# Expert weights by halves in transfers of 2 MB, and a first tile without combine rounds

### What is the reference?

```python
combine = jnp.einsum('nk,nke->ne', weights, jax.nn.one_hot(eid, N_EXPERTS))   # 2 experts per token
def chunk(args):
    tc, cc = args
    a = jnp.einsum('nd,edf->nef', tc, w_gate)      # w_gate, w_up: 32 x 2048 x 512
    u = jnp.einsum('nd,edf->nef', tc, w_up)
    act = jax.nn.silu(a) * u * cc[:, :, None]
    return jnp.einsum('nef,efd->nd', act, w_down)  # w_down: 32 x 512 x 2048
out = lax.map(chunk, ...)
```

### What does the change do?

Tiles 1 to 30 load gate and up weights by halves of the contraction: each of w0 to w3 takes one transfer of 2 MB (w0 and w1 gate and up of the first half, w2 and w3 of the second), and TensorE waits for both slots of a half and frees them together at its end. Tiles 0 and 31, and the overflow tiles, keep the quarters. Tile 0 has no combine rounds; semaphore counts are raised in their place and the memsets of their inputs are dropped. `turned_evac(0)` moves up in VectorE's routing, to before the expert plan is worked out.

```diff
+def tile_landed(slot, t, quarters):
+    base = landed(slot, "expert", 0) - 16
+    if not quarters:
+        return base + 16 * (t + 2)
+    return base + (32 if isinstance(t, int) and t == 0 else 32 * (t + 1) - 16 * (LAST - 1))
...
-            def load_in(n, e, t):
+            def load_in(n, e, t, quarters):
                 claim(f"w{n}", "expert", t)
+                if quarters:
+                    v = W[:, n, :].rearrange("p (g k f) -> p g k f", g=2, k=QC)
+                    for g, src in ((0, gate_v), (1, up_v)):
+                        sp.dma_start(v[:, g], src[e][:, n * QC:(n + 1) * QC, :]).then_inc(slot_in[f"w{n}"], 16)
+                    return
+                v = W[:, n, :].rearrange("p (k f) -> p k f", k=HC)
+                sp.dma_start(v, (gate_v, up_v)[n % 2][e][:, n // 2 * HC:(n // 2 + 1) * HC, :])\
+                    .then_inc(slot_in[f"w{n}"], 16)
...
-            with sp.Fori(FIXED, EXPERTS) as t:
+            with sp.Fori(FIXED, LAST) as t:
                 e = sp.value_load(plan_i[0:1, bass.ds(t, 1)], min_val=0, max_val=EXPERTS - 1)
                 load_expert(e, t)
+            e = sp.value_load(plan_i[0:1, LAST:EXPERTS], min_val=0, max_val=EXPERTS - 1)
+            load_expert(e, LAST, True)
...
-            pool.sem_inc(pt_ready, 1)
-            g.memset(m01[:, :].bitcast(F32), 0.0).then_inc(m01_ready, 1)
-            g.memset(yH[:, :].bitcast(F32), 0.0).then_inc(yH_ready, 1)
-            g.memset(yL[:, :].bitcast(F32), 0.0).then_inc(y_ready, 1)
+            for ready in (pt_ready, m01_ready, yH_ready, y_ready):
+                pool.sem_inc(ready, 1)
...
+            def products(t, ks, w):
+                return [mm(A0[g * TILE:(g + 1) * TILE, :], hsel[:, ks % HC, ks // HC, :], w[:, g],
+                           start=(ks == 0), stop=(ks == KC - 1), skip_group_check=True) for g in range(2)]
+            def by_quarters(t, older):
+                for n in range(4):
+                    pe.wait_ge(slot_in[f"w{n}"], tile_landed(f"w{n}", t, True))
+                    w = W[:, n, :].rearrange("p (g k f) -> p k g f", g=2, k=QC)
+                    for k in range(QC):
+                        gate, up = products(t, n * QC + k, w[:, k])
+                    up.then_inc(slot_free[f"w{n}"], 1)
+                    if n == 1 and older:
+                        combine_before(t)
+            def by_halves(t):
+                for half in range(2):
+                    for n in (2 * half, 2 * half + 1):
+                        pe.wait_ge(slot_in[f"w{n}"], tile_landed(f"w{n}", t, False))
+                    w = W[:, 2 * half:2 * half + 2, :].rearrange("p g (k f) -> p k g f", k=HC)
+                    for k in range(HC):
+                        gate, up = products(t, half * HC + k, w[:, k])
+                    gate.then_inc(slot_free[f"w{2 * half}"], 1)
+                    up.then_inc(slot_free[f"w{2 * half + 1}"], 1)
+                    if half == 0:
+                        combine_before(t)
...
-            with pe.Fori(0, EXPERTS - 1) as e:
+            tile(0, first=True)
+            pe.sem_inc(cmb_done, 8)
+            with pe.Fori(1, EXPERTS - 1) as e:
                 tile(e)
...
             gather_mask(0)
-            dve.sem_inc(add_done, 2)
+            dve.sem_inc(add_done, 10)
...
                     dve.wait_ge(free["A1"], before("A1", "expert") + 1)
+            turned_evac(0)
             link(v.tensor_tensor_scan(R("incl"), ones[:, 0:EXPERTS], R("ov"), 0.0, ALU.mult, ALU.add))
...
-                if not over:
+                if not (first or over):
                     dve.wait_ge(add_done, t * 8 + 2)
                     adds(t, ROUNDS)
...
-            turned_evac(0)
             dve.wait_ge(g2_in, 16 * 4)
-            tile(0)
+            tile(0, first=True)
```

More of the change, by code:

```diff
@@ L98 @@
 ]
-DMAS = {("gate", "w3"): 3, ("expert", "w0"): 2, ("expert", "w1"): 2, ("expert", "w2"): 2, ("expert", "w3"): 2}
+LAST = EXPERTS - 1
+DMAS = {("gate", "w3"): 3}
 BUFFERS = ("qs0", "qs1", "rel0", "rel1", "cg0", "cg1", "pb0", "pb1", "pb2", "pb3", "pT0", "pT1", "vst", "sg0", "sg1")
@@ L414, in _ @@
                         .then_inc(slot_in[f"w{3 - b}"], 16)
-            def load_in(n, e, t):
+            def load_in(n, e, t, quarters):
                 claim(f"w{n}", "expert", t)
-                v = W[:, n, :].rearrange("p (g k f) -> p g k f", g=2, k=QC)
-                for g, src in ((0, gate_v), (1, up_v)):
-                    sp.dma_start(v[:, g], src[e][:, n * QC:(n + 1) * QC, :]).then_inc(slot_in[f"w{n}"], 16)
+                if quarters:
[6 more added lines that the diff above has]
+                    .then_inc(slot_in[f"w{n}"], 16)
             def load_down(n, e, t):
@@ L425, in load_down, with load_expert @@
                              down_v[e][:, 2 * n:2 * n + 2, :]).then_inc(slot_in[f"w{4 + n}"], 16)
-            def load_expert(e, t):
+            def load_expert(e, t, quarters=False):
                 for n in range(4):
-                    load_in(n, e, t)
+                    load_in(n, e, t, quarters)
                 for n in range(2):
@@ L433, in _ @@
             for n in range(4):
-                load_in(n, 0, 0)
+                load_in(n, 0, 0, True)
             sp.wait_ge(full["T1"], before("T1", "shift"))
@@ L452, in _ @@
                     e = sp.value_load(plan_i[0:1, bass.ds(o + EXPERTS, 1)], min_val=0, max_val=EXPERTS - 1)
-                    load_expert(e, o + EXPERTS)
+                    load_expert(e, o + EXPERTS, True)
             for n in range(4):
@@ L1194, in own_combine, with combine_before, tile @@
                     combine(ENDS[r], r)
-            def tile(t, final=False, over=False):
+            def products(t, ks, w):
+                return [mm(A0[g * TILE:(g + 1) * TILE, :], hsel[:, ks % HC, ks // HC, :], w[:, g],
+                           start=(ks == 0), stop=(ks == KC - 1), skip_group_check=True) for g in range(2)]
+            def combine_before(t):
+                pe.wait_ge(pt_ready, t + 1)
+                pe.wait_ge(m01_ready, t + 1)
+                pe.wait_ge(y_ready, t + 1)
+                combine(ROUNDS[0], 0)
+                combine(ROUNDS[1], 1)
+            def by_quarters(t, older):
[18 more added lines that the diff above has]
+                        combine_before(t)
+            def tile(t, first=False, final=False, over=False):
                 if over:
@@ L1203, in tile @@
                 pe.wait_ge(gus_ready, t + 1)
[L1204 to L1219, removed]
-                if not over:
+                older = not (first or over)
+                if first or final:
+                    by_quarters(t, older)
+                else:
+                    by_halves(t)
+                if older:
                     for r in (2, 3):
@@ L1560, in _, with turned_evac @@
             dve.sem_inc(free["L0"], 1)
+            def turned_evac(t):
+                dve.wait_ge(turned_done, t + 1)
+                v.tensor_tensor(hsel, pairL[:, :].rearrange("p (c g s) -> p c g s", c=HC, g=2),
+                                b2c.rearrange("p (g c) -> p c g", g=2).unsqueeze(3).to_broadcast([P, HC, 2, TILE]),
+                                ALU.add).then_inc(hsel_ready, 1)
             def gather_mask(t):
```

### What does the profiler show before the change?

How to read it: one execution, slowest core, us unless ns; L and a number is a source line. 1 busy time by engine, 2 the same in 40 slices (tenths; PEclk the granted TensorE clock), 3 DMA queues, 4 the chain that set the end, 5 groups by cost and what they waited for, 6 DMA issues and landing times.

```text
span 1884.6 us, 26491 instructions
## 1 busy us (share of the span) xinstructions
PE 1760.4 (93%) x9905; PEld 1060.1 (56%) x9905; DVE 769.8 (41%) x1446; ACT 411.5 (22%) x614; POOL 253.8 (13%) x128
## 2 busy tenths in 40 slices
PE   4599999999999999899799999999999999999995
PEld 0178888888899999799333333333333333333332
DVE  1033586666435334544553333333333333333334
ACT  1001111112232232333121121122211222112121
POOL 1000000001554455475000000000000000000000
PEclk8898999999999999899899999999999999999997
DMA  9985487877557766997699999999999999999994
GB/s 398 412 267 171 134 278 257 271 239 247 179 187 245 249 210 218 289 328 280 262 376 423 425 423 424 426 421 426 423 425 425 422 426 422 425 423 425 424 424 201
DMA packets 231538, 627.96 MB, mean 333 GB/s; under 512 B 10684, under 2 KB 186836, under 8 KB 187604
## 3 DMA queue, kind: packets, MB, share of 16 engines
q1 hardware_dynamic: 229552, 621.97, 86.3%
q10 hardware_dynamic: 1956, 5.60, 0.9%
HBM read 622.82 MB, written 2.10 MB: 332 GB/s over the span
## 4 chain that ended last, share of the span: by engine, by line
PE 58%; DMA 35%; DVE 5%; issue 1%; SPq 1%; ACT 0%; DVEq 0%; ACTq 0%
DMA weight_slots<-in_w_e_up 28%; PE bank_A L840 12%; PE bank_A L1210 12%; DMA weight_slots<-in_w_ada 6%; PE bank_L L1026 5%; PE bank_T L1181 4%; PE bank_A L1042 3%; PE bank_A L1043 3%; PE bank_A L1044 3%; PE bank_L L1144 2%; DVE ada_acc L1296 2%; PE bank_OM L1072 1%; PE bank_A L1083 1%; PE bank_T L1083 1%; PE bank_A L1084 1%
## 5 line engine op out<-in xcount | busy, mean ns | idle before, releaser
L1210 PE MATMUL bank_A<-weight_slots,region_m 128*64 128x512 f32 x2048 | 458.4, 596 | 22.6 <-DMA weight_slots<-in_w_e_up 18.9
L1210 PEld LDWEIGHTS bank_A<-weight_slots,region_m 128*64 128x64 f32 x2048 | 142.5, 137 | 316.2 <-issue 275.1
L840 PE MATMUL bank_A<-region_a,weight_slots 128*128 128x256 f32 (+1 forms) x1344 | 283.2, 371 | 2.2 <-DVE region_a L1328 2.2
L840 PEld LDWEIGHTS bank_A<-region_a,weight_slots 128*128 128x128 f32 x1344 | 249.1, 192 | 33.4 <-issue 6.4
L1181 PE MATMUL bank_T<-weight_slots,region_m 128*64 128x512 f32 x1024 | 232.3, 595 | 1.9 <-DVE region_m L1752 1.9
L1724 DVE TENSOR_TENSOR x_resid<-x_resid,bank_OM 128x512 f32<-128x512 f32 x130 | 83.6, 684 | 295.1 <-PE bank_OM L1168 295.1
L1296 DVE SCALAR_TENSOR_TENSOR ada_acc<-weight_slots,c_T,ada_acc 128x256 f32<-128x256 f32 x360 | 188.8, 524 | 12.9
L508 POOL TENSOR_TENSOR weights_low<-weight_slots,weights_high 128x1024 fp32r<-128x1024 f32 x64 | 160.0, 2511 | 194.9 <-ACT weights_high L664 193.2
L1042 PE MATMUL bank_A<-h_high,weights_high 128*128 128x256 f32 x512 | 148.9, 291 | 3.9 <-DVE h_low L1480 3.9
L1181 PEld LDWEIGHTS bank_T<-weight_slots,region_m 128*64 128x64 f32 x1024 | 70.6, 137 | 134.7 <-issue 132.6
L1043 PE MATMUL bank_A<-h_low,weights_high 128*128 128x256 f32 x512 | 145.9, 285 | 0.0
(11 more groups left out here) (320 smaller groups left out, 1882.6 us busy)
## 6 DMA issues: line engine op xcount, KB each, us to landing
weight_slots<-in_w_e_gate SPq DMA_DIRECT2D x128, 1024.0 KB, 21.1
weight_slots<-in_w_e_up SPq DMA_DIRECT2D x128, 1024.0 KB, 23.2
weight_slots<-in_w_e_down SPq DMA_DIRECT2D x64, 2048.0 KB, 22.1
weight_slots<-in_w_ada SPq DMA_DIRECT2D x48, 2048.0 KB, 11.5
weight_slots<-in_w_in SPq DMA_DIRECT2D x38, 2048.0 KB, 13.6
weight_slots<-in_w_o SPq DMA_DIRECT2D x8, 2048.0 KB, 9.4
weight_slots<-in_w_a_up SPq DMA_DIRECT2D x16, 512.0 KB, 4.6
weight_slots<-in_w_b_out SPq DMA_DIRECT2D x8, 1024.0 KB, 8.3
```

The source lines that it names most:

```text
L840: last = mm(bank[name][:, t0:S], w[:, k, j * P:(j + 1) * P], hT[:, k, t0:], start=(k == 0), stop=(k == KC - 1))
L1210: last = mm(A0[g * TILE:(g + 1) * TILE, :], hsel[:, ks % HC, ks // HC, :], w[:, g, k, :], start=(ks == 0), stop=(ks == KC - 1), skip_group ...
```

### How fast was the old version?

| | us |
|---|---|
| time, median of 3 runs (range) | 1886.31 (1884.12 to 1887.27) |
| profiled execution, time | 1886.38 |
| profiled execution, span | 1884.6 |
| TensorE busy | 1760.4 (93%) |
| VectorE busy | 769.8 (41%) |
| ScalarE busy | 411.5 (22%) |
| weights' DMA queue q1, 621.97 MB, share of 16 DMA engines | 86.3% |

### What happened to the run time?

Run time went down by 0.8%.

| | before | after |
|---|---|---|
| time, median (range), 4 runs each | 1885.46 us (1884.12 to 1887.27) | 1871.20 us (1868.15 to 1872.57) |
| profiled execution, time | 1886.38 us | 1872.57 us |
| profiled execution, span | 1884.6 us | 1870.8 us |
| packets on queue q1 | 229552 | 212272 |

The ratio is 0.992, with a 95% interval of 0.9907 to 0.9933: 14.3 us faster, and outside the range of 1878.5 to 1888.5 us that was predicted. A packet is here a piece of a row that an engine moves in one go, of 8 KB before and 16 KB after for gate and up weights. Of the 17280 packets that are gone, 15360 are the larger rows (512 fewer in each of 30 tiles), and 1920 are the small packets under 512 B, 16 with each of the four transfers that a tile no longer makes.

The account below looks back on a forecast made before the run. The prediction took nearly the whole expert stage to be bound by the weight stream at 424 GB/s. Earlier start and later end summed to 1886.3 - 3.5 + 2.3 = 1885.1 us; it predicted 1885 us, range 1878.5 to 1888.5.

Parts of the forecast that it names:

- the transfers of 2 MB: Gate and up weight loads: larger transfers should do nothing for the stream's rate of 424 GB/s.
- the earlier start of the stream: Tile 0, the plan and the weight stream start about 3.5 us earlier, which moves the end.
- the window of 10 to 60 us: Kernel's first 50 us, nearly all 2 MB transfers, also ran at 424 GB/s; given as evidence of no rate gain.
- a stream 1% quicker: Strongest way to clearly faster: larger pieces speed the weight stream, 8 us off; chance 0.34 of over 0.2% faster.
- evicting tile 0's tokens at once: VectorE before tile 0: turned tokens, ready at 918.8 us, evicted then and not at 921.18 us, 2.3 us earlier.
- the rounds between its second and third quarter: Tile 0: two combine rounds, from 931.16 to 932.29 us, leave it, saving 1.1 us.
- rounds 2 and 3: Tile 0's combine rounds that hide behind an eviction, so they add nothing to the sum.
- The cost at the end: Tiles 30 and 31: a half leaves 7.2 us of products, a quarter 3.6 us; 3.6 less 1.3, 2.3 us later.
- The feared stall: First ten tiles: slots freed too late stop the stream some 0.5 us a tile, 1890 us; chance 0.13 of over 0.2% slower.

### Why was the prediction wrong?

**The main cause of the outcome is a faster weight stream, from larger packets.** The prediction took the transfers of 2 MB to be worth nothing for the stream's rate, and this is the step that failed. Measured in the expert stage, the period of a tile fell from 29.68 to 29.365 us; over the 28 periods between the waits of tiles 2 and 30 that is 8.8 us. With the halves alone, and tile 0 as it was, the kernel took 1878.1 us against 1886.0 us. The rest of the gain is the earlier start of the stream: with only the changes to tile 0 the kernel took 1878.1 us too, with the old period of 29.68 us, and 5.5 us of that lie between the turning of tile 0's tokens and the first load of tile 2.

The prediction had argued from the window of 10 to 60 us, where most bytes move in transfers of 2 MB (18.76 of 21.21 MB) and the rate is also 424 GB/s. It was no clean sample, because a second queue ran beside them with 1084 packets for 2.43 MB. These are the packets of that window and of 1000 to 1830 us, both in the kernel before, and of 1000 to 1830 us in the changed kernel:

```profile
DMA packets 2374, 21.21 MB, mean 424 GB/s; under 512 B 820, under 2 KB 844, under 8 KB 972
DMA packets 40265, 351.97 MB, mean 424 GB/s; under 512 B 4470, under 2 KB 4470, under 8 KB 4470
DMA packets 24960, 355.49 MB, mean 428 GB/s; under 512 B 2768, under 2 KB 2768, under 8 KB 2768
```

Divided by 16 engines and the window's length, an engine handled 2.97, 3.03 and 1.88 packets a us, and the rates are 424, 424 and 428 GB/s. So the early window agreed with the steady stretch at like numbers of packets, and could say nothing of what fewer would give. This fits, but no run varied the small inputs.

**It is the packet, not the transfer.** The change made both larger: 1 MB to 2 MB, and 8 KB to 16 KB. With transfers kept at 2 MB and each row laid down in pieces of 8 KB, the period went back to 29.67 us, and the kernel to 1883.1 us, though each of these rows was read from one run of 16 KB. With pieces of 4 KB it was 30.27 us, and 1898.3 us. The steps are 9.5 and 9.4 ns for each further packet of a DMA engine. The Trainium skill, in "DMA: Bandwidth & Descriptors", section "Measured (HBM→SBUF, 128 partitions, SWDGE, issued from GpSimd)", gives about 10.5 ns a packet for a transfer of 4 KB issued from GpSimd, which is its floor of about 0.67 us divided by all of its 64 packets. The 9.4 to 9.5 ns here are of like size, but they are for each packet of one engine out of 16, with packets of 4 to 16 KB in a saturated stream. No run here has such a small transfer, so the likeness may be chance.

That the change halves the gate and up packets could have been counted before the run. Their price could not be read from the windows it used, since both had some 3 packets a us. The DMA share stood at 1.01 in the steady stretch, so whatever an engine spends on a packet beside its bytes is time of the stream. The prediction named a stream 1% quicker, worth 8 us, as its strongest way to clearly faster. That is its size almost to the microsecond, but the term stayed out of the sum, and the time it gives, 1877 us, even lay outside the stated range.

**The earlier start of the stream: right in kind, 3.5 us forecast, 5.5 us measured.** The forecast was made of 2.3 us for evicting tile 0's tokens at once and 1.1 us for the rounds between its second and third quarter. The eviction did come 2.2 us earlier after the turning of the tokens (1.2 us behind its start, where it was 3.4 us) and the products 2.3 us earlier, and the rounds' 1.1 us are gone. What was missed is TensorE's clock. Before, the engine idled for 3.71 us ahead of tile 0 and its first 32 products took 8.69 us. In windows from 922 to 926 us the granted clock was 0.57, which is 1.2 GHz for most of that stretch. After, it idled for 1.43 us, the clock stayed at 1.00 (2.4 GHz), and 32 products took half of 13.96 us. The clock is 1.6 us of this: with the early eviction alone, and the rounds kept, the 32 products took 7.09 us, the stretch up to the first load of tile 2 was 3.9 us shorter, and the time was 1882.2 us against 1886.9 us. The other 0.4 us lies in rounds 2 and 3, which the prediction took to be wholly hidden: from the end of the fourth quarter to the next matmuls it was 1.06 us and became 0.69 us. A third case stands in the trace of the kernel with the halves alone: at one late tile TensorE waited 2.22 us for data, the granted clock was then 0.56 from 1428 to 1431 us, and the 32 products took 8.78 us where other tiles took 7.09 us. The Trainium skill states in "TensorE: Matmul & The Clock Gate", section "What's actually happening", that an idle array falls back to 1.2 GHz; by that rule the traces agree.

These are the windows that show the clock, of the kernel before and then of the one with the early eviction alone; the last three columns are the granted clock, the DMA share and GB/s:

```profile
922.00:926.00 4.00, 3.46 (x10) 1.12 (x12) 1.37 (x5) 0.00 (x0) 0.00 (x0) 0.57 0.02 4
```

```profile
922.00:926.00 4.00, 3.46 (x17) 1.44 (x19) 3.69 (x11) 0.00 (x0) 0.00 (x0) 1.00 0.00 0
```

**The cost at the end: 2.3 us forecast, about 1 us measured.** A half starts after its second slot has landed and so leaves 7.1 us of products where a quarter left 3.65 us, which is 3.4 us and not the 3.6 us of the sum. From the last wait of tile 30 to the end of the span the changed kernel took 69.07 us against 68.16 us, 0.9 us more. The late part is real: tile 31 no longer waits for data at any quarter. But it had waited three times before, for 0.31, 0.18 and 1.31 us, and the forecast took only the last one off; with all three off, 1.6 us are left. The stretch to the end of the span lay between 67.7 and 68.7 us in five further traces, so 0.9 us is within its scatter. Up to the end of tile 31's gate and up products it is steadier: 34.5 us before and 35.7 us in each of four kernels with halves, 1.2 us more.

**The feared stall did not come.** The prediction's way to slower was that slots freed by halves come too late in the first ten tiles. In the changed kernel the DMA share is 0.98 to 1.03 in every window read between 960 and 1800 us.

### What carries over to other kernels?

In a stage where the DMA share is 1.0, count packets and not only bytes and transfers: each cost an engine some 9.5 ns here, so going from 8 KB to 16 KB in two thirds of the bytes was worth 1.1% of the stage. Measure a rate by the period of a wait that recurs, over many tiles, and before a window stands in for another, compare how many packets each has in a microsecond. Where a short wait ahead of a burst of matmuls is shortened, look at the granted clock of the burst too, because here 2.3 us less of idle time gave back 3.9 us.

### What did the runs show of the hardware?

With each gate and up transfer cut into two of 1 MB, one into partitions 0 to 63 and one into 64 to 127, and the same packets of 16 KB, the four runs took 2464.7 to 2683.6 us, against 1871.2 us with 128 partitions a transfer. In the traced run, of 2676.1 us, the stage ran at 221 GB/s with the DMA engines 94% busy. Many slices of 1.25 us stood at 197 to 210 GB/s. The Trainium skill, in "DMA: Bandwidth & Descriptors", section "The descriptor swizzle", says that, in a transfer to 128 partitions, the two halves of the partitions are written through different ports, eight for each; a transfer into one half would then have half of the ports. The measured half rate fits that, but no run here shows the ports.
